# Two-layer hybrid decoder trunk on one core: attention outputs moved behind the last transposes and split in high and low parts

### What is the reference?

```python
ks = gather(k, idx); vs = gather(v, idx)
s = einsum('bqhd,bqkhd->bqhk', qb, ks) * (dh ** -0.5)
s = where(valid[:, :, None, :], s, -inf)
p = softmax(s, axis=-1)
return einsum('bqhk,bqkhd->bqhd', p, vs)
```

### What was edited?

- `v_tok` becomes `v_hi` (ScalarE's copy, fp32r) and `v_lo` (a subtraction on VectorE, step `vl`), and the shares `p_t` become `p_hi` (ScalarE's copies, fp32r) and `p_lo` (four subtractions on VectorE, steps `tl0` to `tl3`, function `low_shares`). The subtractions read the transposes or v from the PSUM bank and the high part from SBUF.
- `p_hi` and `p_lo` are stored by key block over all 512 queries. The output products of all query blocks are issued together behind T3: for key block b three products (`v_hi` by `p_hi`, `v_lo` by `p_hi`, `v_hi` by `p_lo`) over the queries from 128 b on, which are 512, 384, 256 and 128 columns for b = 0 to 3, twelve products in all.
- The dense products between are shared out anew: 12 behind each of T0, T1 and T2 and 14 behind T3 (4 each in the last head, as before). TensorE waits once, for the last copy and for `tl3`, ahead of the twelve.
- VectorE's order becomes: `vl` between the row maximum of block 3 and the shares of block 1; behind the shares `tl0`, `tl1`, rotary of q, `tl2`, rotary of k, `tl3`, gate.
- ScalarE's copy of v waits also for the output products of the head before.

```diff
--- before.py
+++ after.py
@@ -232,9 +232,11 @@
         rest0 = ob0 + NH * ROW
         sg_a = sb("sg_a", [KD, SEQ], at=sg0)
         o_b = sb("o_b", [NH, SEQ], at=ob0)
-        v_tok = sb("v_tok", [NC, P], at=rest0)
+        v_hi = sb("v_hi", [NC, P], F32R, at=rest0)
+        v_lo = sb("v_lo", [NC, P], F32R, at=rest0 + (1 + 2 * NC) * ROW)
         s_m = [sb(f"s_m{j}", [SEQ], at=rest0 + (1 + j) * ROW) for j in range(NC)]
-        p_t = [sb(f"p_t{j}", [NC, P], at=rest0 + (1 + NC + j) * ROW) for j in range(NC)]
+        p_hi = sb("p_hi", [NC, SEQ], F32R, at=rest0 + (1 + NC) * ROW)
+        p_lo = sb("p_lo", [NC, SEQ], F32R, at=rest0 + (2 + 2 * NC) * ROW)
 
         oa_lo = sb("oa_lo", [NH, SEQ], F32R, at=slot(0))
         mg_hi = sb("mg_hi", [KD, SEQ], F32R, at=sg0)
@@ -400,8 +402,9 @@
         bias_v = steps("bias_dve", [f"bias{t}" for t in TOPK_TILES])
         dsa_fa = steps("dsafront_act", ["xq", "xsq", "xk", "xsk", "xv", "ga"])
         dsa_fv = steps("dsafront_dve", ["cq", "snq", "q", "ck", "snk", "k", "ga"])
-        dsa_p = steps("dsa_pe", ["vt"] + [f"S{t}" for t in qt4] + [m for t in qt4 for m in (f"T{t}", f"O{t}")])
-        dsa_v = steps("dsa_dve", ["go0", "m0", "n0", "go1", "m1", "n1", "go2", "m2", "n2", "i0", "p0", "go3", "m3", "n3", "i1", "p1", "i2", "p2", "i3", "p3"])
+        dsa_p = steps("dsa_pe", ["vt"] + [f"S{t}" for t in qt4] + [f"T{t}" for t in qt4] + ["O"])
+        dsa_v = steps("dsa_dve", ["go0", "m0", "n0", "go1", "m1", "n1", "go2", "m2", "n2", "i0", "p0", "go3", "m3", "n3", "vl", "i1", "p1", "i2", "p2", "i3", "p3"]
+                      + [f"tl{t}" for t in qt4])
         dsa_a = steps("dsa_act", ["vt"] + [f"e{t}" for t in qt4] + [f"T{t}" for t in qt4] + ["o"])
         split_a = steps("split_act", [f"{w}{k}" for w in "ab" for k in ks])
         split_v = steps("split_dve", [f"{w}{k}" for w in "ab" for k in ks])
@@ -873,7 +876,9 @@
             def dsa(l, hd, ahead):
                 t = l * NH + hd
                 act.wait_ge(dsa_p.sem, dsa_p.after(t, "vt"))
-                copy(v_tok[:], chunks(bank[2])).then_inc(dsa_a.step("vt"), 1)
+                if hd > 0:
+                    act.wait_ge(dsa_p.sem, dsa_p.after(t - 1, "O"))
+                copy(v_hi[:], chunks(bank[2])).then_inc(dsa_a.step("vt"), 1)
 
                 def exps(q):
                     n = (q + 1) * P
@@ -889,10 +894,10 @@
                     exps(NC - 1)
                 for q in qt4:
                     act.wait_ge(dsa_p.sem, dsa_p.after(t, f"T{q}"))
-                    copy(p_t[q][:, :q + 1, :], chunks(bank[3 + q])[:, :q + 1, :]).then_inc(dsa_a.step(f"T{q}"), 1)
+                    copy(p_hi[:, :q + 1, q * P:(q + 1) * P], chunks(bank[3 + q])[:, :q + 1, :]).then_inc(dsa_a.step(f"T{q}"), 1)
                     if q in (0, 2) and ahead:
                         dsa_front(l, hd + 1, 1 + q // 2)
-                act.wait_ge(dsa_p.sem, dsa_p.after(t, f"O{NC - 1}"))
+                act.wait_ge(dsa_p.sem, dsa_p.after(t, "O"))
                 copy(o_b[:, hd, :], bank[7][:]).then_inc(dsa_a.step("o"), 1)
                 if ahead:
                     dsa_front(l, hd + 1, 3)
@@ -1441,11 +1446,27 @@
                     row_max(q)
                 shares(0)
                 row_max(NC - 1)
+                dve.wait_ge(dsa_a.sem, dsa_a.after(t, "vt"))
+                if hd > 0:
+                    dve.wait_ge(dsa_p.sem, dsa_p.after(t - 1, "O"))
+                tt_(v_lo[:], chunks(bank[2]), v_hi[:].bitcast(F32), ALU.subtract).then_inc(dsa_v.step("vl"), 1)
                 for q in range(1, NC):
                     shares(q)
+
+                def low_shares(q):
+                    dve.wait_ge(dsa_a.sem, dsa_a.after(t, f"T{q}"))
+                    own = slice(q * P, (q + 1) * P)
+                    tt_(p_lo[:, :q + 1, own], chunks(bank[3 + q])[:, :q + 1, :], p_hi[:, :q + 1, own].bitcast(F32), ALU.subtract).then_inc(dsa_v.step(f"tl{q}"), 1)
+
+                low_shares(0)
+                low_shares(1)
                 if ahead:
                     dsa_front(l, hd + 1, 0)
+                low_shares(2)
+                if ahead:
                     dsa_front(l, hd + 1, 1)
+                low_shares(3)
+                if ahead:
                     dsa_front(l, hd + 1, 3)
 
             def merge(l, i):
@@ -1943,12 +1964,13 @@
                     for b in range(q + 1):
                         last = nc.tensor.transpose(chunks(bank[3 + q])[:, b, :], s_m[q][:, b * P:(b + 1) * P], ident)
                     last.then_inc(dsa_p.step(f"T{q}"), 1)
-                    fill(8, KD // 2)
-                    pe.wait_ge(dsa_a.sem, dsa_a.after(t, f"T{q}"))
-                    for b in range(q + 1):
-                        last = mm(chunks(bank[7])[:, q, :], v_tok[:, b, :], p_t[q][:, b, :], b == 0, b == q)
-                    last.then_inc(dsa_p.step(f"O{q}"), 1)
-                    fill(6 if q < NC - 1 else 0)
+                    fill(12 if q < NC - 1 else 14, KD // 2)
+                pe.wait_ge(dsa_a.sem, dsa_a.after(t, f"T{NC - 1}"))
+                pe.wait_ge(dsa_v.sem, dsa_v.after(t, f"tl{NC - 1}"))
+                for b in range(NC):
+                    for v, p in ((v_hi, p_hi), (v_lo, p_hi), (v_hi, p_lo)):
+                        last = mm(bank[7][:, b * P:], v[:, b, :], p[:, b, b * P:], b == 0 and v is v_hi and p is p_hi, b == NC - 1 and p is p_lo)
+                last.then_inc(dsa_p.step("O"), 1)
                 if not last_head:
                     d.finish()
 
```

### Where does the old version spend its time?

The page is one execution under the profiler, slowest core; times in us unless marked ns, Lnnn a source line. Parts: engine busy times, 40 slices in busy tenths (PEclk is TensorE's granted clock), DMA queues, the critical chain, the costliest instruction groups (busy, mean ns, idle before and its releaser), DMA issues.

```text
span 2278.7 us, 32926 instructions
## 1 busy us (share of the span) xinstructions
PE 2234.0 (98%) x12820; PEld 1831.7 (80%) x12820; DVE 1148.9 (50%) x2175; ACT 999.2 (44%) x2237; POOL 1118.6 (49%) x824
## 2 busy tenths in 40 slices
PE   8999999999999999999999999999999999999998
PEld 6788887788778888888877888878887888888886
DVE  7678874544443344440186778734446334444302
ACT  7545654555533433332366545545555234333322
POOL 4456545344355555554446466443333555555542
PEclk9999999999999999999999999999999999999999
DMA  4212121222233333333322211212222333333332
GB/s 154 75 52 54 59 57 43 74 75 79 65 93 97 93 97 97 97 97 97 91 78 70 61 51 53 57 47 74 75 76 68 97 98 93 98 97 97 97 97 89
DMA packets 98938, 183.35 MB, mean 80 GB/s; under 512 B 11104, under 2 KB 11360, under 8 KB 98784
## 3 DMA queue, kind: packets, MB, share of 16 engines
q1 hardware_dynamic: 98784, 181.26, 27.3%
HBM read 179.12 MB, written 2.10 MB: 80 GB/s over the span
## 4 chain that ended last, share of the span: by engine, by line
PE 87%; DVE 7%; ACT 4%; issue 1%; POOL 1%; DMA 0%; SPq 0%; DVEq 0%; ACTq 0%; POOLq 0%
PE bank L1572 85%; PE bank L1648 2%; DVE conv_acc L1033 1%; ACT w_hi L616 1%; PE bank L1944 1%; DVE ob_lo L1030 1%; DVE left L1239 1%; POOL mt_even L555 0%; DVE inv L1030 0%; DVE bank L1030 0%; PE bank L1642 0%; ACT oa_hi L627 0%; DMA residual<-x_t 0%; DVE z_act L1033 0%; ACT decay L755 0%
## 5 line engine op out<-in xcount | busy, mean ns | idle before, releaser
L515 POOL TENSOR_TENSOR w_lo<-w_raw,w_hi 128x512 fp32r<-128x512 f32 x668 | 924.8, 1406 | 1065.7 <-ACT w_hi L616 1065.6
L1572 PE MATMUL bank<-xn_hi,w_lo 128*128 128x512 f32 x1840 | 745.0, 405 | 0.0
L1572 PE MATMUL bank<-xn_hi,w_hi 128*128 128x512 f32 x1840 | 736.5, 400 | 4.9 <-DVE conv_acc L1033 4.0
L1572 PE MATMUL bank<-xn_lo,w_hi 128*128 128x512 f32 x1840 | 730.2, 397 | 0.0
L616 ACT ACTIVATE w_hi<-w_raw 128x512 fp32r<-128x512 f32 x668 | 385.1, 624 | 641.9 <-PE bank L1572 636.5
L1572 PEld LDWEIGHTS bank<-xn_hi,w_hi 128*128 128x128 f32 x1840 | 346.6, 188 | 82.0 <-DVE conv_acc L1033 7.1
L1572 PEld LDWEIGHTS bank<-xn_hi,w_lo 128*128 128x128 f32 x1840 | 346.7, 188 | 71.8 <-issue 5.8
L1572 PEld LDWEIGHTS bank<-xn_lo,w_hi 128*128 128x128 f32 x1840 | 346.9, 189 | 68.1 <-issue 1.9
L1030 DVE TENSOR_TENSOR residual<-residual,bank 128x512 f32<-128x512 f32 x32 | 22.0, 687 | 252.8 <-PE bank L1572 252.4
L1572 PE MATMUL bank<-mid_hi,w_hi 128*128 128x512 f32 x352 | 136.9, 389 | 0.0
L1572 PE MATMUL bank<-mid_lo,w_hi 128*128 128x512 f32 x352 | 136.9, 389 | 0.0
(11 more groups left out here) (268 smaller groups left out, 3428.0 us busy)
## 6 DMA issues: line engine op xcount, KB each, us to landing
w_raw<-w_tiles SPq DMA_DIRECT2D x668, 256.0 KB, 2.6
residual<-x_t SPq DMA_DIRECT2D x4, 512.0 KB, 6.1
out_t<-normalised SPq DMA_DIRECT2D x8, 256.0 KB, 2.1
rope<-rope SPq DMA_DIRECT2D x2, 512.0 KB, 6.2
mats<-mats SPq DMA_DIRECT2D x1, 576.0 KB, 3.8
vecs_all<-vecs SPq DMA_DIRECT2D x1, 129.0 KB, 8.1
mats<-mats SPq DMA_DIRECT2D x1, 128.0 KB, 7.3
vecs_all<-vecs SPq DMA_DIRECT2D x1, 4.0 KB, 1.7
```

Source lines behind the costliest of these rows:

```text
L515: nc.gpsimd.tensor_tensor(w_lo[j][:], w_raw[j][:], w_hi[j][:].bitcast(F32), ALU.subtract).then_inc(s_lo, 1)
L1572: return nc.tensor.matmul(out, lhsT, rhs, start=start, stop=stop)
```

### How fast was the old version?

| what | value |
|---|---|
| time, median of 3 runs | 2280.46 us (2280.45 to 2281.4) |
| profiled execution, its own time | 2280.53 us |
| its span, first to last instruction | 2278.7 us |
| TensorE busy, share of the span | 2234.0 us, 98% |
| VectorE, ScalarE, GpSimd busy | 1148.9, 999.2, 1118.6 us |
| mean granted TensorE clock | 0.994 of full speed |

### Faster or slower?

Run time went up by 0.71%.

The changed kernel takes 2296.59 us, median of four runs (2295.52 to 2299.45), against 2280.45 beside it: a ratio of 1.0071 with a 95% interval of 1.0055 to 1.0087, slower by 16 us. Its profiled execution took 2297.40 us with a span of 2295.6, 16.9 more than the span before.

A forecast was written before the change was run, and what follows sets the result against it. TensorE, busy 98% of the span, was taken as the bound. A 1.7 us wait less 0.33 saved gave +1.37 a head, +19.2 over 14, plus 0.55 twice: +20.3 on 2280.53, forecast 2301 us, range 2290 to about 2312.

The forecast's parts named there:

- The wait: Ahead of the twelve output products in 14 heads: TensorE stands 1.7 us for tl3, late behind both rotaries.
- the sum: VectorE's queue in one head, added operation by operation from tl1 at 456.13 to tl3's end at 464.67.
- The stretched operations: Rotaries of q and k on VectorE: four of six operations take over 1 us beside GpSimd's low-weight work.
- The rule of the Trainium skill: VectorE and GpSimd port pair: exclusive lock makes a held rotary operation need 0.69 us afterwards; wait 2.0 instead of 1.7.
- The saving: TensorE's output products per head: twelve cost 1.89 us against ten at 2.22, 0.33 us less.
- the rival of narrow products at the fp32 price: Output products: 128-column ones cost 0.222 us, 2306 us in all, or 2322 with 256-column ones too; chance 0.10.
- The last heads: Last head of each layer, no rotary, four dense products behind T3: outputs end 0.55 us later, twice.
- Rival 1: Rotary finds GpSimd idle, six operations at 0.69 us, no wait, only the saving left: 2277 us; chance 0.08.
- one pair met: Rotaries meet just one GpSimd pair: wait about 0.2 us, no change within 4 us; chance 0.04 shared with another rival.

The follow-up runs named there:

- e1: Changed kernel with VectorE's rotary of q ahead of tl0 and tl1, rotary of k ahead of tl2 and tl3; 2274.81 us, 0.9981 of the kernel before.
- e2: Changed kernel with tl3 moved ahead of the rotary of k, rotary of q left behind tl1; 2276.01 us, 0.9984 of the kernel before.
- e6: Changed kernel with GpSimd's second pair of low-weight operations alone held until the rotary of k is done; 2275.51 us, 0.9976 of the kernel before.
- e4: Changed kernel with dense products shared out 8, 8, 8, 26 instead of 12, 12, 12, 14, so transposes come earlier; 2297.17 us, 1.0076 of the kernel before.
- e7: Kernel before the change, with VectorE's rotary of q made to wait for ScalarE's copy of T1; 2280.41 us, ratio 0.9993.
- e5: Changed kernel with both of GpSimd's low-weight pairs held until the rotary of k is done; 2288.87 us, 1.0034 of the kernel before.
- e9: Changed kernel with the eight high-share products issued first, waiting for tl3 only ahead of the four low-share ones; 2276.70 us, 0.9984 of the kernel before.
- e3: Changed kernel with GpSimd's two low-weight pairs held until the rotary of q and of k respectively is done; 2281.57 us, 1.0004 of the kernel before.

### Why was the prediction right, and where it was off?

**The wait.** This was the right mechanism with the right place: `tl3` behind both rotaries behind the copy of T1, with GpSimd in between. e1 takes the rotary of q out from behind the copy of T1, e2 takes that of k out from ahead of `tl3`, e6 takes one pair away, and each time the wait goes; e4 and e7 show that neither the transposes nor the late rotary alone makes it. Its size was forecast at 1.7 us and was 1.36. `tl3` ended 13.84 us behind T0 (465.74) and not 14.18. The error is for the most part in the joints: the sum let each VectorE operation start only when the one before had ended, but one that does not depend on it starts 0.07 to 0.08 us before that (457.13 + 0.42 is 457.55, and `rq` starts at 457.47; the same at 460.58, 461.05 and 465.06). The first of these four made no difference, since the rotary of q ended 8.76 us behind T0, as forecast. The other three make 0.23 of the 0.34, and the rest are small gaps that the sum had put between the operations. Against it stands that the twelve products cost 0.1 more than forecast behind the wait. The head grew by 1.13 us and not by 1.37, which times 14 is 3.4 of the 4.4 us by which the time was too high.

**The stretched operations.** The working has three of six (the second of q, the first two of k), while the last paragraph of the prediction said four. Three it was, but the second and third of k: its first started at 461.05, 0.06 before the pair, and went through in 0.68. The joint ahead of it decided that order, since by these rows it would have started behind the pair, had it come 0.08 us later. The pair took 3.48 us for it and not 2.99, and the rotary of k still took about the 4.1 us of the sum.

**The rule of the Trainium skill.** By the exclusive lock, held for the whole instruction, of the Trainium skill's "SBUF — State Buffer", section "SBUF: two separate sides", the prediction estimated a full 0.69 us after each low-weight operation and 2.0 us of wait; the 0.3 more in 14 heads are 4 us, not the 5 it named. In the changed kernel the second operation of q ended at 459.93, 0.55 behind the pair's end (456.38 + 3.00), as in the earlier trace rows; the measured value stands, and why it is less than 0.69 no run shows. Two other points of the same section of the Trainium skill's "SBUF — State Buffer" agree with the trace: the first to start goes through and the other is held (0.68 us for `rk` at 461.05, 3.48 for the pair at 461.11), and a subtraction that reads a bank is not touched (0.42 for `tl1` in the middle of the pair at 456.38). For the latter the prediction had named, a single group of the merge and not every stage; `tl1` is the better evidence.

**The products.** The saving was sized at 0.33 us a head and is 28.03 - 27.68 = 0.35. The twelve cost 1.91 us in e1, forecast 1.89; the 128-column ones take 0.11, so the rival of narrow products at the fp32 price is out. After a wait they take 0.08 more, since the first product has no stream in front of it.

**The last heads.** +0.42 each, forecast +0.55. The chain (shares behind `vl`, T1, copy of T3, `tl3`) is that of the prediction, and its wait of 0.7 us is there (outputs at 625.36, TensorE ready at 624.62). T1 came 1.53 us behind T0 (620.79 and 619.26) where the sum had 1.74, in part by the same joints, and the twelve products took back 0.1 of that.

**Rival 1**, the side on which the change would have been no loss, was priced at 2277 us by taking the wait away. e1, e2 and e6 are kernels without the wait in the 14 heads, at 2274.8 to 2276.0, though none of them has all six operations at 0.69; e5 has, and lost the gain to late low weights. What rival 1 said of one pair met, a wait of about 0.2 us, was too high: e6 has none. From the end of `tl1` to that of `tl3` VectorE needed 6.2 us there, 5.3 in e5 and 8.2 in the changed kernel, where the prediction had 5.6 without and 8.5 with both pairs.

### What carries over to other kernels?

When an operation is put behind work that fills an engine's idle time, ask what is late in that queue and who waits behind it: here 2.6 us of subtractions a head cost nothing in two orders of the same instructions (e1, e2) and 22 us in a third. An operand that is made last should be waited for last, ahead of only those products that use it (e9). When a transfer or an engine is moved out of the way, follow where it lands; e3 moved the collision to the rotary of k, and e5 turned it into a wait for low weights.

### What did the hardware show beyond the forecast?

- A VectorE operation with one SBUF operand can be held as well. The scaling of the 512 shares (L1443) took 1.32 us at 450.85, beside the pair at 450.59, where the kernel before had it at 0.49 (448.82), started 0.36 ahead of GpSimd's pair; in the last head of the changed kernel, with no GpSimd work beside it, it took 0.49 again (621.37). It had been pushed there by `vl`, which the prediction had costed at nothing; rightly so for the end, since `tl1` waited until 457.13 anyway.
- Of the three 128-column products at the end the first took 0.06 us to the next start (467.54 to 467.60 in the changed kernel) and the others 0.11. Its neighbour ahead has 256 columns; behind a narrow product the next start comes 0.11 later, the pace of the one-column products of the earlier trace rows.
